# Seventeen weight slots over dead storage, panel ga ahead of panel wa, the last slab in quarters

**Profiler page.** The page is one execution under the profiler, slowest core; times in us unless marked ns, Lnnn a source line. Parts: engine busy times, 40 slices in busy tenths (PEclk is TensorE's granted clock), DMA queues, the critical chain, the costliest instruction groups (busy, mean ns, idle before and its releaser), DMA issues.

```text
span 317.9 us, 5789 instructions; the slowest of 8 cores (307.1 to 317.9 us)
## 1 busy us (share of the span) xinstructions
PE 275.2 (87%) x2482; PEld 170.3 (54%) x2482; DVE 122.9 (39%) x273; ACT 101.7 (32%) x226; POOL 8.7 (3%) x19
## 2 busy tenths in 40 slices
PE   0589999999987999998799999979799999767753
PEld 0588897999963555646536556634333333212212
DVE  0875758598865225142102564222210000000232
ACT  2852759916243142815011301410111110000151
POOL 0000003000010000002200000000000000000000
PEclk9997999999977999999759999999999999999995
DMA  7999340041309999849306699999999999999800
GB/s 185 272 328 334 120 134 1 2 132 55 81 7 296 320 321 343 316 174 324 161 0 264 266 273 281 328 332 347 316 332 337 329 349 337 335 347 343 299 7 33
DMA packets 11402, 74.41 MB, mean 234 GB/s; under 512 B 1264, under 2 KB 1904, under 8 KB 2928
## 3 DMA queue, kind: packets, MB, share of 16 engines
q1 hardware_dynamic: 11376, 74.03, 70.3%
HBM read 73.77 MB, written 0.26 MB: 233 GB/s over the span
## 4 chain that ended last, share of the span: by engine, by line
PE 59%; DMA 14%; DVE 13%; ACT 7%; issue 4%; SPq 1%; DVEq 0%; ACTq 0%
PE dense L1005 28%; DMA ring_b<-stream 10%; PE extra L800 5%; DMA xn<-x_in 4%; PE extra L858 3%; PE dense L732 3%; PE dense L733 2%; PE dense L734 2%; PE extra L904 2%; PE extra L832 2%; PE dense L1021 2%; PE dense L1046 2%; DVE a_wide L1609 1%; ACT junk L1146 1%; PE extra L745 1%
## 5 line engine op out<-in xcount | busy, mean ns | idle before, releaser
L732 PE MATMUL dense<-n_hi,kv_hi 128*128 128x264 f32 x128 | 40.8, 318 | 12.4 <-DVE kv_lo L1383 11.6
L733 PE MATMUL dense<-n_lo,kv_hi 128*128 128x264 f32 x128 | 38.2, 298 | 0.0
L734 PE MATMUL dense<-n_hi,kv_lo 128*128 128x264 f32 x128 | 38.2, 298 | 0.0
L1005 PE MATMUL dense<-ring_b,k_t 128*64 128x512 f32 x96 | 32.7, 597 | 2.5 <-DMA ring_b<-stream 1.4
L732 PEld LDWEIGHTS dense<-n_hi,kv_hi 128*128 128x128 f32 x128 | 26.0, 203 | 13.3 <-DVE kv_lo L1383 11.6
L733 PEld LDWEIGHTS dense<-n_lo,kv_hi 128*128 128x128 f32 x128 | 26.1, 204 | 0.2 <-issue 0.2
L734 PEld LDWEIGHTS dense<-n_hi,kv_lo 128*128 128x128 f32 x128 | 25.9, 203 | 0.0
L1005 PE MATMUL dense<-ring_a,n_own 128*64 128x512 f32 x80 | 25.6, 635 | 0.3 <-ACT conv_t L1279 0.3
L1005 PE MATMUL dense<-ring_a,k_t 128*64 128x512 f32 x72 | 24.8, 594 | 1.0 <-issue 1.0
L1005 PE MATMUL dense<-ring_a,k_tok 128*64 128x512 f32 x48 | 18.7, 599 | 6.3 <-DMA ring_a<-stream 6.3
L1005 PE MATMUL dense<-ring_b,k_tok 128*64 128x512 f32 x56 | 21.8, 596 | 0.0
(11 more groups left out here) (292 smaller groups left out, 447.1 us busy)
## 6 DMA issues: line engine op xcount, KB each, us to landing
ring_b<-stream SPq DMA_DIRECT2D x30, 1024.0 KB, 12.9
ring_a<-stream SPq DMA_DIRECT2D x28, 1024.0 KB, 14.6
ring_c<-stream SPq DMA_DIRECT2D x6, 1024.0 KB, 16.3
xn<-x_in SPq DMA_DIRECT2D x4, 528.0 KB, 10.5
a_wide<-stream SPq DMA_DIRECT2D x2, 1024.0 KB, 16.1
ring_a<-stream SPq DMA_DIRECT2D x2, 512.0 KB, 9.0
masks<-masks_in SPq DMA_DIRECT2D x1, 800.0 KB, 17.2
h_t<-x_own SPq DMA_DIRECT2D x1, 256.0 KB, 17.1
```

The source lines that it names most:

```text
L732: mm(o, kv_hi[:, i % 2, w], n_hi[:, k, t], start=first_k, stop=False)
L733: mm(o, kv_hi[:, i % 2, w], n_lo[:, k, t], start=False, stop=False)
L734: last = mm(o, kv_lo[:, i % 2, w], n_hi[:, k, t], start=False, stop=last_k)
L1005: last = mm(dense[half(e), j % 2, :], x, weights(*at), start=k == 0, stop=last_unit)
```

**Timings so far.**

| | us |
|---|---|
| median of three runs (lowest, highest) | 321.68 (320.12, 322.52) |
| the profiled execution | 319.72 |
| span of its slowest core (core 1) | 317.9 |
| spans of its eight cores | 307.1 to 317.9 |
| busy on core 1: PE, DVE, ACT, POOL | 275.2, 122.9, 101.7, 8.7 |
| mean rate of the DMA queues | 234 GB/s |

**Reference program.**

```python
n = rms_norm(h, g_mix);  proj = n @ w_in         # b, c, x | q, k, v | z | beta, alpha | ga, gd
y_a  = c * dwconv3(b * x)                        # gated convolution
y_dn = rms_norm(gated_delta_rule_both_ways(silu(dwconv3(q, k, v)))) * silu(z)
h = h + (sigmoid(ga) * (y_a @ w_a_out) + sigmoid(gd) * (y_dn @ w_dn_out)) @ w_o
h = h + relu(rms_norm(h) @ w_ff1)**2 @ w_ff2
h = h + sigmoid(rms_norm(h) @ w_ple_gate) * (p @ w_ple_proj)
return rms_norm(h, g_final)
```

**Change tried.**

- `JOBS`: ga comes ahead of wa. The multiplication of the two on DVE moves from ga's end to wa's. The slabs are loaded in the new order.
- 17 slots. `ring_c`'s two slots and the one in `a_wide` are free after the last `cross2` ("inverse": the load waits for `trix_s`), a slot in `z_wide` after the last of the maps ("maps"), one in `yx` after scan step 4 ("scan"). So that this storage is dead by then, the maps and the scan keep their results in `k_t`, `junk`, `h_tok`, `q_sq`, `q_conv` and `yx`.
- Two slots of `ring_b` lie over the raw input and are opened when the input has been read ("input"), during the projection.
- `own_qk` moves ahead of `maps` 0, since the maps now overwrite the keys that it reads; PE's own-chunk maps wait for DVE's first product of it.
- The last slab is loaded by four DMAs of one panel piece each, and each of its units waits for its own quarter.
- `final` turns the tokens early, by plain transposes as soon as each half is added; DVE multiplies by the gains while the squares are summed; the reciprocal root is spread by one matmul of 64 columns and multiplied in last.

By the planner's rule the loads then run: 4 to 6 as before in kind, 7 and 8 into the two input slots, 9 and 10 on slots of the key slabs, 11 to 15 on the five slots opened by the last `kv`, 16 to 21 on slots of c, q, x and b, 22 to 24 on the three "inverse" slots, 25 to 28 on slots of b, x and z, 29 to 32 on slots of ga, 33 "maps", 34 and 35 on slots of wa, 36 and 37 of gd, 38 "scan", 39 to 41 of gd and pp, 42 and 43 of wd, 44 to 47 of wo, then f1 and f2.

```diff
-for _w, _n in (("wa", 2), ("ga", 2), ("gd", 2), ("pp", 2), ...
+for _w, _n in (("ga", 2), ("wa", 2), ("gd", 2), ("pp", 2), ...
...
-    for step in (("maps", 0), ("maps", OWN_MAPS), ("maps", 1), ("own_qk",), ("rows",), ("maps", 2), ("own_q",),
+    for step in (("own_qk",), ("maps", 0), ("maps", OWN_MAPS), ("maps", 1), ("rows",), ("maps", 2), ("own_q",),
...
-SLOTS_A, SLOTS_B, SLOTS_C = 5, 7, 3
+SLOTS_A, SLOTS_B, SLOTS_C = 5, 7, 5
+INPUT_SLOTS = KD * XC // SLAB
...
-FREE_FROM += [(SCHEDULE.index(("kv", KV_TILES - 1, KD - 1)), SLOTS_A + i, "kv") for i in range(SLOTS_B)]
-FREE_FROM += [(SCHEDULE.index(("links", NB - 1)), SLOTS_A + SLOTS_B + i, "links") for i in range(SLOTS_C - 1)]
-FREE_FROM += [(SCHEDULE.index(("step", 4)), SLOTS - 1, "scan")]
+FREE_FROM += [(SCHEDULE.index(("small", KD - 1)), SLOTS_A + i, "input") for i in range(INPUT_SLOTS)]
+FREE_FROM += [(SCHEDULE.index(("kv", KV_TILES - 1, KD - 1)), SLOTS_A + i, "kv") for i in range(INPUT_SLOTS, SLOTS_B)]
+FREE_FROM += [(SCHEDULE.index(("cross2", GROUPS - 1)), SLOTS_A + SLOTS_B + i, "inverse") for i in range(3)]
+FREE_FROM += [(SCHEDULE.index(("maps", NB - 1)), SLOTS - 2, "maps"), (SCHEDULE.index(("step", 4)), SLOTS - 1, "scan")]
...
-        w_map = [by_head(c_lin, i) for i in (0, 1, 5, 6)]
+        late_slots = (ring_c[:, 0], ring_c[:, 1], a_lin, z_lin, yx_lin)
+        w_map = [by_head(k_lin, i) for i in range(NB)]
...
+                if by == "input":
+                    sp.wait_ge(ba_s, 1)
+                    sp.wait_ge(nown_s, 1)
+                    sp.wait_ge(ssq_s, KD - 1)
...
+                elif by == "inverse":
+                    sp.wait_ge(trix_s, GROUPS)
+                elif by == "maps":
+                    sp.wait_ge(maps_s, NB + 1)
...
-                sp.dma_start(slab(s), stream[s]).then_inc(slab_s[SLOT[s]], 16)
+                if s == LOADS[-1]:
+                    for i in range(KS):
+                        at = slice(i * PW, (i + 1) * PW)
+                        sp.dma_start(slab(s)[:, at], stream[s][:, at]).then_inc([*last_s, slab_s[SLOT[s]]][i], 16)
+                else:
+                    sp.dma_start(slab(s), stream[s]).then_inc(slab_s[SLOT[s]], 16)
...
                 elif b == OWN_MAPS:
+                    pe.wait_ge(qkd_s, 1)
...
             def own_qk_():
-                pe.wait_ge(wmap_s, 2)
+                pe.wait_ge(trix_s, 1)
...
             def own_q_():
                 pe.wait_ge(oqk_s, DIRS)
+                pe.wait_ge(wmap_s, 2)
...
-                if at == 0:
+                if s == LOADS[-1] and at < KS - 1:
+                    pe.wait_ge(last_s[at], 16)
+                elif at == (KS - 1 if s == LOADS[-1] else 0):
                     wait_slab(pe, s)
...
             def final():
+                for c in range(2):
+                    pe.wait_ge(hadd_s, c + 1)
+                    for i in (2 * c, 2 * c + 1):
+                        last = nc.tensor.transpose(extra[:, 2 + c, i * P:(i + 1) * P], fin_tok[:, i * P:(i + 1) * P], ident)
+                    last.then_inc(fturn_s, 1)
                 pe.wait_ge(hsq_s, 4)
...
                 pe.wait_ge(fdiag_s, 1)
-                for i in range(H):
-                    last = mm(extra[:, 2, i * P:(i + 1) * P], fin_tok[:, i * P:(i + 1) * P], diag_tok, start=True, stop=True)
-                last.then_inc(fturn_s, 1)
+                mm(extra[:, 1, 0:C], ones[0:C, :], rstd_tok, start=True, stop=True).then_inc(rstd_s, 1)
...
+                scaled(0)
                 dve.wait_ge(fsum_s, 1)
                 V.tensor_scalar(x, extra[:, 0, 1:2], 1.0 / D, EPS, ALU.mult, ALU.add).then_inc(fvar_s, 1)
+                scaled(1)
                 dve.wait_ge(froot_s, 1)
                 link(rsqrt_steps(x, root, q, to))
-                V.tensor_scalar(diag_tok, ident, to, None, ALU.mult).then_inc(fdiag_s, 1)
-                dve.wait_ge(fturn_s, 1)
+                V.tensor_scalar(rstd_tok, ident[0:C, 0:C], to[0:C], None, ALU.mult).then_inc(fdiag_s, 1)
+                dve.wait_ge(rstd_s, 2)
```

More of the change, by code:

```diff
@@ L72 @@
 JOBS = [(("q", 0), ("c", 0)), ("halo", ("q", 0)), (("b", 0), ("x", 0)), ("halo", ("b", 0), ("x", 0)), (("z", 0),)]
-for _w, _n in (("wa", 2), ("ga", 2), ("gd", 2), ("pp", 2), ("wd", 2), ("wo", 2), ("f1", D_FF // PW), ("f2", 2), ("pg", 2)):
+for _w, _n in (("ga", 2), ("wa", 2), ("gd", 2), ("pp", 2), ("wd", 2), ("wo", 2), ("f1", D_FF // PW), ("f2", 2), ("pg", 2)):
     JOBS += [((_w, _i), (_w, _i + 1)) for _i in range(0, _n, 2)]
@@ L366, in encoder_block @@
         halo_sb = sb("halo_sb", [P, H, 4])
-        ring_c = sb("ring_c", [P, SLOTS_C - 1, SLAB])
+        ring_c = sb("ring_c", [P, 2, SLAB])
         yx = sb("yx", [P, 2, GROUPS, GB, H, C])
@@ L427, in encoder_block @@
         k_run = yx_lin.rearrange("p (b h n) -> p b h n", b=NB, h=H)
-        a_wide_slot = a_lin
-        own_diag_lin, own_rows_lin = (c_lin[:, i * HP:(i + 1) * HP] for i in (2, 3))
-        w_map = [by_head(c_lin, i) for i in (0, 1, 5, 6)]
[L431 to L434, removed]
+        late_slots = (ring_c[:, 0], ring_c[:, 1], a_lin, z_lin, yx_lin)
         kept_lin, kept = junk[:].rearrange("p b n -> p (b n)"), junk[:]
         k_lin = k_t[:].rearrange("p h n -> p (h n)")
+        own_diag_lin, own_rows_lin = kept_lin, h_tok[:]
+        w_map = [by_head(k_lin, i) for i in range(NB)]
+        u_back, w_back = by_head(q_conv[:].rearrange("p e h n -> p (e h n)"), 0), by_head(yx_lin, 0)
+        step_map = [None, *(by_head(yx_lin, i) for i in range(4)), by_head(k_lin, 2), by_head(h_tok, 0)]
+        own_q_lin, own_q = k_lin[:, 0:HP], [by_head(k_lin, d, C) for d in range(DIRS)]
+        own_q_last_lin, own_q_last = q_sq[:].rearrange("p h n -> p (h n)"), q_sq[:]
         o_acc, w_end, state = (by_head(k_lin, i) for i in (0, 1, 3))
@@ L444, in encoder_block @@
         sig_tok = sig[:].rearrange("p e i n -> p (e i n)")
-        sq_tok, diag_tok = out_sb[:].rearrange("p k n -> p (k n)"), mixed_tok[:, 0:P]
+        sq_tok, rstd_tok = out_sb[:].rearrange("p k n -> p (k n)"), sigd_tok[0:C, 0:C]
         o_diag = own_x[:, 0]
@@ L465, in encoder_block @@
         slab_s = [sem(f"slab_landed{i}") for i in range(SLOTS)]
+        last_s = [sem(f"last_quarter_landed{i}") for i in range(KS - 1)]
         ones_s, out_s = sem("ones_made"), sem("out_stored")
@@ L474, in encoder_block @@
         tok_s, kcopy_s, vcopy_s, ksq_s = (sem(n) for n in ("kv_turned", "k_copied", "v_copied", "k_squared"))
-        ba_s, bac_s, bexp_s, beta_s, aexp_s, abs_s, exp_s, g_s = (sem(n) for n in (
-            "small_done", "small_copied", "beta_exp", "beta_made", "a_exp", "alpha_abs", "alpha_exp", "gate_made"))
+        ba_s, bac_s, bexp_s, aexp_s, abs_s, exp_s, g_s = (sem(n) for n in (
+            "small_done", "small_copied", "beta_exp", "a_exp", "alpha_abs", "alpha_exp", "gate_made"))
         gsum_s, ecol_s, ksum_s, kroot_s = (sem(n) for n in ("gate_summed", "decay_columns", "k_sq_made", "k_root"))
@@ L483, in encoder_block @@
             "ident32_made", "seed_made", "level_made", "decayed_keys_made"))
-        gx_s, coef_s, kdec_s = (by_group(n) for n in ("gates_spread", "factors_spread", "decay_factors"))
+        gx_s = by_group("gates_spread")
         scol_s, trix_s, ownx_s = sem("scan_columns_made"), sem("scan_inverse"), sem("own_inverse")
@@ L521, in slab @@
                 return ring_b[:, r - SLOTS_A]
-            return ring_c[:, r - SLOTS_A - SLOTS_B] if r < SLOTS - 1 else a_wide_slot
+            return late_slots[r - SLOTS_A - SLOTS_B]
         def wait_slab(eng, s):
@@ L654, in load @@
                 by = FREED_BY[s]
-                if by == "kv":
+                if by == "input":
+                    sp.wait_ge(ba_s, 1)
+                    sp.wait_ge(nown_s, 1)
+                    sp.wait_ge(ssq_s, KD - 1)
+                elif by == "kv":
                     sp.wait_ge(kv_s, KV_TILES)
-                elif by == "links":
-                    sp.wait_ge(link_s, NB - 1)
-                    sp.wait_ge(oq_s, 1)
+                elif by == "inverse":
+                    sp.wait_ge(trix_s, GROUPS)
+                elif by == "maps":
+                    sp.wait_ge(maps_s, NB + 1)
                 elif by == "scan":
@@ L1462, in log_decays @@
                 link(V.tensor_scalar(beta[:], beta[:], 1.0, None, ALU.add))
-                V.reciprocal(beta[:], beta[:]).then_inc(beta_s, 1)
+                link(V.reciprocal(beta[:], beta[:]))
             def key_factors():
@@ L1741, in evac @@
                 what = JOBS[j][0][0]
-                if what == "ga":
-                    wait_direct(dve, "ga")
+                if what == "wa":
+                    wait_direct(dve, "wa")
                     V.tensor_tensor(mixed_tok, mixed_tok, sig_tok, ALU.mult).then_inc(gated_s, 1)
@@ L1768, in final, with scaled @@
             def final():
+                def scaled(c):
+                    dve.wait_ge(fturn_s, c + 1)
+                    at = slice(2 * c, 2 * c + 2)
```

(14 more changed lines are left out.)

**Predicted.** The weight stream was taken to set the end: last landing 288.3 plus 0.9 for one unit gives 289.2; the tail's 8.8 makes 298.0, 1.8 beside the span 299.8, 1.0 for the median 300.8; range 295 to 308 us.

**Outcome.** Change in run time: -6.1%.

The changed kernel takes 305.53 us in the median of its runs beside 321.83 us for the kernel before; the ratio, from undisturbed runs, is 0.939 with a 95% interval from 0.932 to 0.945. The profiled execution took 301.32 us, and the span of its slowest core (core 5) is 299.5 us; the spans of its eight cores are 294.9 to 299.5. The forecast was 298.0 for that span, 299.8 for the profiled execution and 300.8 for the median.

A forecast was written before the change was run, and what follows sets the result against it.

The forecast's parts named there:

- The order of ga and wa: Dense units after own_q: ga first removes PE's 3.06 us wait for `ya` and the half clock; PE 9.9 us earlier.
- The stream: Weight loads from 145.6 us on run at their own rate, 3.38 then 3.13 us per slab; last landing 288.3, against 303.67.
- The quarters: Last slab in four DMAs: one unit (0.88 us) instead of four (3.84) behind the last landing; pg ends at 289.2.
- PE ready: End of f2 and pg: PE alone could finish pg at 285.0, so the weight loads' 289.2 decides, by 4 us.
- The final norm: Tail: small diagonal and 64-column matmul replace the wide diagonal and its turns; 1.6 us saved (1.1 to 2.0), 10.4 to 8.8.
- Input slots: Two loads move into the projection, where the weight loads do nearly nothing; cost and gain 0.
- The move of `own_qk` and its waits: Ahead of maps 0: PE's portions change places, new waits are covered; 0 taken, 2 us once if the cover failed.
- PE's clock falls anyway: Rival, chance 0.14: the half-speed stretch stays or comes at another wait before f2; PE only 3.06 us earlier, 303.5 us.
- The slots do nothing: Rival, chance 0.03: a load in front waits for something late, only PE's 9.9 us pull the weight loads; 306.3 us.
- a new wait: Rival, chance 0.08: a reordered step holds PE as `ya` did and the clock falls after it; 306.5 us.
- Contention: Rival, chance 0.05: full-share weight loads beside the maps slow the engines' accesses; 325 us if slower by over 1%.
- the signs named beforehand: Right if no slice under 250 GB/s, no half clock from 140 to 250 us, under 1.5 us from last landing to sigmoid.

**Why the prediction came out as it did.**

The slowest core's span came out 1.5 us above the forecast: 0.1 in the last landing, 1.1 between it and the sigmoid, 0.3 in the tail. That this is so little is in part luck, as the steps show.

**The order of ga and wa.** Right: the wait went, and the clock stayed up near 150 us on every core. The step said PE would be 9.9 us earlier; wd starts at 200.45 on the slowest core, where it started at 210.67, so 10.2. But 9.9 is the gain of a core with the whole 13.7 us at 0.50. On the median core wd's start went from 206.3 to 199.1, 7.1 us, as two cores had had a short fall and two none. The mechanism stands on three runs: the order alone and filling the wait alone each keep the clock, and putting wa back brings wait and fall back.

**The stream.** Load 22 was to land at 145.6 and landed at 145.35, issued 1.0 us earlier than reckoned and 0.8 us longer on its way; the last landing was put at 288.3 and came at 288.4. That agreement is two errors that cancel. Loads 23 to 41 landed 60.25 / 19 = 3.17 us apart, not 3.38, as the stream ran at 336 and 346 GB/s beside maps and scan, not at the 310 of the earlier trace rows: 4.0 us earlier. And "by the rates below they are needed by 193 and 207" failed: with a faster stream the queue was empty at 205.6, before load 42 could be issued at 205.79. Loads 42 to 47 took 24.4 us (load 47 landed at 230.04), where the sum had 3.38 + 5 x 3.13 = 19.0; load 42 alone took 6.9 of them, and loads 44 and 45, which wait for wo, came 4.5 and 4.4 us after the one before. That step had 2.6 us of margin; the faster rate took it, and the fall at wd, which no step had, ended wd 1.7 us later. The rest, loads 48 to 66, came 1.1 us faster than forecast. The last slab's four quarters took 2.6 us together, from load 65's landing at 285.82.

**The quarters.** The step that four quarters take "no more than a whole slab" was right; "pg's last unit then ends at 288.3 + 0.9" was mis-sized: 1.9 us, not 0.9. A unit takes 0.88 us and a quarter lands every 0.64, so the units fall behind, and pg ends four units and the row norm's matmuls (3.84 us) after the first quarter, whatever the last does. The gain is thus the three spacings, 3 x 0.64 = 1.9 us (2.1 by the run), not the 2.9 of 3.84 - 0.9. The text allowed for 0.5 late and took 0.

The Trainium skill (DMA: Bandwidth & Descriptors, section Bandwidth) advises transfers of 1 MiB and more. Four quarters behind a full queue landed within 2.6 us here, where the estimate from the page's fit was 10.4. That fit stands in its section on the anatomy of one DMA, for DMAs issued by GpSimd; these are issued by SP.

**PE ready.** The forecast had PE 4 us ahead of the stream at the end. It is level: load 62 landed at 277.06, f2's last units need it, and pg's units then run back to back. "The stream with 289.2 still decides, by 4 us" overlooked that f2's last slab comes late by the same stream. On the eight cores PE is ready for the first quarter between 1.0 us before its landing and 0.2 us after it, and load 62 in quarters only moved the pause to load 64, so the miss cost next to nothing; that the two are so level is luck.

**The final norm.** 8.8 us was forecast for the tail and 9.1 measured; the saving was put at 1.6 and is 1.3, near the low bound of 1.1. The term that missed is the clock: in the tail's window from 293.60 it is 0.50, the squares' sum takes 0.63 and the 64-column matmul 0.70 us. In the kernel with the whole slab, whose core 0 still had the clock there, they took 0.44 and 0.45, and its tail is 298.1 - 289.4 = 8.7.

**Edits costed at nothing.** Input slots: 0, shown by a run. The move of `own_qk` and its waits: PE has no wait there, and is busy 20.00 of 20.00 us from 130 to 150 and again from 150 to 170; undoing it alone was not tried.

**The rivals.** "PE's clock falls anyway" did not come true at 150 us but is the one with something in it: a fall came "at another wait, before f2", of 3.4 us and for 1.8 us of time, not 6.85. "The slots do nothing" and "a new wait" are what the kernels with the old slots and with wa first measured: their sums gave spans of 293.8 + 0.9 + 8.8 = 303.5 and of 303.7; the runs gave 304.2 and 305.6 for the median core, and 307.8 and 309.0 for the slowest core of their fastest executions. Contention did not show: unit times under a full stream stayed at 7.02 us for eight.

Of the signs named beforehand these came out wrong: a slice of 152 GB/s in the stream, a stretch at 0.50 at 201 us, 2.0 us and not under 1.5 from the last landing to the sigmoid, and pg's units back to back at the end.

**How the parts add up.** With ga first the runs put 3.8 us on the order, 6.2 on the slots, 2.1 on the quarters and 1.3 to 1.7 on the norm: 13.4 to 13.8, where the whole is 311.1 - 298.0 = 13.1. Without the order the other three bring only 311.1 - 305.6 = 5.5, with a wait that is longer than before. That fits with slots that need PE to release slabs early, and a gain of PE that needs slots to pull the stream along; no run separates the two.

Why the clock falls at wd on all cores after the change, and on one of eight before it, stays open. The same two waits stand ahead of wd in every kernel without the fillers, but the fall came on one of eight cores before, on five of eight with ga first alone, and on eight of eight after. That the waits have a part in it is shown, since filling them removed it on all eight; what else it takes is not.

**What to carry to other kernels.**

A wait of a few us in front of PE can cost more than itself, because the clock can fall with it: look for the granted clock behind each wait, and move independent work, or a few unused matmuls, into it. Price such a gain on more than the slowest core: the 9.9 us of that one were 7.1 on the median one. Slots that open early may only move the hole in a stream (here three of them brought nothing, and two more 5.3 to 5.9 us), and a slot's due time must be compared again once the stream gets faster. When the last transfer is split and its parts land faster than they are used (0.64 against 0.88 us here), the gain is bounded by the work behind the first part, not the last.

**What had not been expected of the hardware.**

The half clock came after waits of just 1.18 and 0.62 us with 1.10 us of small matmuls between, and two unused matmuls in the waits kept it away. The Trainium skill (TensorE: Matmul & The Clock Gate, Part 1) describes the low clock as the default state that activity lifts; the two filled kernels agree with that, with a granted clock of 1.00 where it had been 0.50. And the weight stream was no slower beside the maps and the scan (336 and 346 GB/s at a share of 1.00) than beside the dense layers (335 GB/s in the earlier trace rows). In the kernel before it had been 310 in the scan at a share of 0.99; why it differs is not shown.
